# The output of a retention chunk: packed 64-wide matmuls against zero-padded full ones

## The chip, the core and the metric

The kernel runs on one core of a Trainium2 chip. The metric is device time in microseconds of one execution, the median of several. The core's engines run at the same time and meet at semaphores: TensorE (PE in the profile; PEld is its weight load), VectorE (DVE), ScalarE (ACT), GpSimd (POOL) and SyncE (SP), which issues the transfers.

## The reference, cut to what matters

The program is a decoder trunk of two layers over 1024 tokens and 1024 channels. In each layer four token mixers run side by side, their results are projected, gated and summed, and a channel mixer follows (dense in layer 0, eight experts in layer 1). The change touches one of the token mixers, the chunkwise retention, with 4 heads of 64 channels and 8 chunks of 128 tokens:

```python
scores = jnp.einsum('bnihd,bnjhd->bnhij', qc, kc) * decay
o_inner = jnp.einsum('bnhij,bnjhd->bnihd', scores, vc)
kv_chunk = jnp.einsum('bnjhd,bnjhe->bnhde', kc * k_decay[:, :, None], vc)
def step(state, kv_n):
    return state * chunk_decay + kv_n, state
_, prev = lax.scan(step, init, kv_chunk.transpose(1, 0, 2, 3, 4))
o_cross = jnp.einsum('bnihd,bnhde->bnihe', qc * q_decay[:, :, None], prev)
o = head_layer_norm((o_inner + o_cross).reshape(B, S, H, dk), ret_g)
```

For each chunk and head, the output is the decayed scores times the values of the chunk, plus the decayed queries times a 64x64 state that the chunks before have left.

## The kernel before, in words

`build` runs phases one after the other, with a barrier of all engines behind each. The retention lies in `back_phase` (line 1040), once per layer. The backbone of that phase is 32 gate columns (`j`), each in two halves of 512 tokens. In each half TensorE makes 24 matmuls of the input projection (lines 259 to 261: three products of the high and low parts of two operands split in two) and two f32 matmuls of a branch projection (line 1314, 128x512, which the trace shows as four records, since an f32 matmul is shown as two). ScalarE takes the sigmoid of the first result (line 1352), and VectorE multiplies and sums (lines 1430 to 1436). For each column SP loads 512 KB of weights (line 1118), ScalarE rounds them to the high part (`round_w`, line 1344) and GpSimd forms the low part (`rest_w`, line 1162); both are double buffered.

The other mixers are cut into pieces that hang behind the halves: after half number `g = 2j + half` each engine calls its own `beside(g)`. This is an order written out by hand. TensorE's `beside` is a slot between the last line 1314 matmul of a half and the first line 259 matmul of the next. The retention's chunks fill the slots g = 11 to 27. At an odd step `2c + 11` TensorE runs `r_chunk_in(c)` (line 1208: four transposes of keys and values), and then `r_chunk_out(c - 1)` (line 1240). At the step behind it runs `r_chunk_kv(c)` (line 1220, not for the last chunk) and `r_chunk_scores(c)` (line 1230). So 8 outputs and 7 key-value products fall in each layer. Heads 2t and 2t+1 lie in rows 0 to 63 and 64 to 127 of tile t.

- `r_chunk_kv`: for each head a matmul of 128 rows and 64 columns of weights (`kd`) with 64 columns of values (`vt`), into a column half of bank 4. The trace marks the tile form as `128*64`.
- `r_chunk_scores`: for each head a matmul of the form `64*128`.
- `r_chunk_out`: for each head a `128*64` matmul with the values as weights and the decayed scores (`pr`) streamed (line 1249) and, from the second chunk on, a `64*64` matmul with the state as weights and the decayed queries (`qd`) streamed (line 1252), which adds to the same place of bank 5. A `drain` of TensorE (line 1254) then raises the semaphore `o`.

ScalarE copies the transposed values out (line 1371) and the finished output (line 1374, waits for `o`). VectorE forms `kd` (`r_keys`, line 1487), and in `r_scores` the new state (line 1496, two instructions over 128 rows), `qd` (line 1502) and the decayed scores (line 1505). The waits of `r_chunk_out` are for `pr`, `qd`, the state, and the copy of the output before.

Of the kernel before, what the change touches and what calls it, by code (L numbers as in the profile page):

```python
# [22 lines left out]
F32 = mybir.dt.float32  # L23
# [4 lines left out]
ALU = mybir.AluOpType  # L28
# [1011 lines left out]
def back_phase(nc, m, a, l):  # L1040
# [21 lines left out]
    r_sine = [m.place(f"r_sine{l}{b}", [P, S], F32, R + (128 + 4 * b) * KB) for b in range(2)]  # L1062
    pr = [m.place(f"rt_p{l}{b}", [P, 2, 2 * P], F32, R + (88 + 2 * b) * KB) for b in range(2)]
    kd = [m.place(f"rt_kd{l}{b}", [P, MIX], F32, R + (92 + b) * KB) for b in range(2)]
    vt = [m.place(f"rt_vt{l}{b}", [P, MIX], F32, R + (94 + b) * KB) for b in range(2)]
    qd = [m.place(f"rt_qd{l}{b}", [P, 2, P], F32, R + (144 + b) * KB) for b in range(2)]
    state = [m.place(f"rt_state{l}{b}", [P, 2, HD], F32, R + 140 * KB + 512 * b) for b in range(2)]
    out = m.place(f"rt_out{l}", [P, 2, S], F32, R + 128 * KB)
    r_sq = [m.place(f"rt_sq{l}{h}", [P, 2, HALF], F32, at) for h, at in enumerate((m.Z0, R + 96 * KB))]
    r_rstd = [m.place(f"rt_rstd{l}{h}", [P, 2, HALF], F32, at) for h, at in enumerate((m.Z0 + 4 * KB, R + 100 * KB))]  # L1070
# [17 lines left out]
    with phase(nc, "raw0", "raw1", "br0", "br1", "hi_ready", "lo_ready", "halves", "prods", "sig", "gated", "summed", "m_hi", "m_lo",  # L1088
               "x_in0", "x_in1", "added", "stored", "next_in", "x_squared", "x_piled", "x_summed", "x_root",
               "gelu", "g_squared", "g_summed", "g_root", "g_inv", "g_normed", "g_turned", "vt_in", "mixed", "biased", "y2",  # L1090
               "q_in", "k_in", "v_load", "g_in", "r_turned", "cosed", "sined", "rotated", "kv_turned", "kd_in", "v_in", "kv", "state", "qd",
               "scored", "decayed", "o", "o_in", "mean", "centred", "r_squared", "r_summed", "r_root", "r_inv", "r_scaled", "silu", "y3",
               "ada0", "ada1", "ada_mult", "ada_sum", "ada_out", "folded") as (block, s):

# [81 lines left out]
        def _(pe):  # L1176
# [31 lines left out]
            def r_chunk_in(c):  # L1208
                if c == 0:
                    pe.wait_ge(s.rotated, 4)  # L1210
                    pe.wait_ge(s.v_load, 32)
                else:
                    pe.wait_ge(s.state, 2 * c + 1)
                    pe.wait_ge(s.decayed, c)
                for bank, src in ((4, rk), (6, rv)):
                    for t in range(2):
                        last = pe.transpose(m.ps[:, bank, P * t:P * t + P], src[:, t, P * c:P * c + P], cst[:, K_ID:K_ID + P])
                last.then_inc(s.kv_turned, 1)

            def r_chunk_kv(c):  # L1220
                pe.wait_ge(s.kd_in, c + 1)
                pe.wait_ge(s.v_in, c + 1)
                for h in range(NG):
                    rows = slice(HD * (h % 2), HD * (h % 2) + HD)
                    cols = slice(HD * h, HD * h + HD)
                    last = pe.matmul(m.ps[rows, 4, HD * (h // 2):HD * (h // 2) + HD], kd[c % 2][:, cols], vt[c % 2][:, cols],
                                     start=True, stop=True)
                last.then_inc(s.kv, 1)

            def r_chunk_scores(c):  # L1230
# [9 lines left out]
            def r_chunk_out(c):  # L1240
                pe.wait_ge(s.decayed, c + 1)
                pe.wait_ge(s.qd, c + 1)
                pe.wait_ge(s.state, 2 * c + 1)
                if c:
                    pe.wait_ge(s.o_in, c)
                for h in range(NG):
                    rows = slice(HD * (h % 2), HD * (h % 2) + HD)
                    dst = m.ps[rows, 5, P * (h // 2):P * (h // 2) + P]
                    pe.matmul(dst, vt[c % 2][:, HD * h:HD * h + HD], pr[c % 2][:, h % 2, P * (h // 2):P * (h // 2) + P],
                              start=True, stop=(c == 0), skip_group_check=True)  # L1250
                    if c:
                        pe.matmul(dst, state[c % 2][rows, h // 2, :], qd[c % 2][rows, h // 2, :], start=False, stop=True,
                                  skip_group_check=True)
                pe.drain().then_inc(s.o, 1)

            def r_block_sums(h, src, sem):
                for t in range(2):
# [81 lines left out]
        def _(act):  # L1339
# [18 lines left out]
            def beside(g):  # L1358
                if g < 2:
                    act.wait_ge(s.g_summed, g + 1)  # L1360
                    act.activation(g_rstd[g][:, :], pair(g), ACT.Sqrt, bias=cst[:, K_EPS:K_EPS + 1], scale=1.0 / HD).then_inc(s.g_root, 1)
                elif g < 4:
                    act.wait_ge(s.g_turned, g - 1)
                    act.activation(flat(g_vt[g - 2]), pair(g - 2), ACT.Copy).then_inc(s.vt_in, 1)
                elif CHUNK0 <= g <= CHUNK0 + 2 * ST and (g - CHUNK0) % 2 == 0:
                    c = (g - CHUNK0) // 2
                    if c < ST:
                        act.wait_ge(s.kv_turned, c + 1)
                        if c >= 2:
                            act.wait_ge(s.o, c - 1)  # L1370
                        act.activation(vt[c % 2][:, :], m.ps[:, 6, 0:MIX], ACT.Copy).then_inc(s.v_in, 1)
                    if c:
                        act.wait_ge(s.o, c)
                        act.activation(out[:, :, P * (c - 1):P * c], m.ps[:, 5, 0:MIX].rearrange("p (t n) -> p t n", t=2),
                                       ACT.Copy).then_inc(s.o_in, 1)
                elif RNORM0 <= g < RNORM0 + 2:
                    h = g - RNORM0
                    act.wait_ge(s.centred, h + 1)
                    act.activation(r_sq[h][:, :, :], out[:, :, toks[h]], ACT.Square).then_inc(s.r_squared, 1)
                elif RNORM0 + 2 <= g < RNORM0 + 4:  # L1380
                    h = g - RNORM0 - 2
                    act.wait_ge(s.r_summed, h + 1)
                    act.activation(flat(r_rstd[h]), pair(h), ACT.Sqrt, bias=cst[:, K_EPS:K_EPS + 1], scale=1.0 / HD).then_inc(s.r_root, 1)
                    if h == 1:
                        act.wait_ge(s.g_in, 32)
                        act.activation(flat(rg), flat(rg), ACT.Silu).then_inc(s.silu, 1)
# [36 lines left out]
        def _(dve):  # L1423
# [56 lines left out]
            def r_keys(c):  # L1480
                if c == 0:
                    dve.memset(state[0][:, :, :], 0.0).then_inc(s.state, 1)
                    dve.wait_ge(s.sined, 4)
                dve.wait_ge(s.kv_turned, c + 1)
                if c >= 2:
                    dve.wait_ge(s.kv, c - 1)
                dve.tensor_tensor(kd[c % 2][:, :], m.ps[:, 4, 0:MIX], cst[:, K_KDEC:K_KDEC + MIX], ALU.mult).then_inc(s.kd_in, 1)

            def r_scores(c):
                if c < ST - 1:  # L1490
                    dve.wait_ge(s.kv, c + 1)
                    dve.wait_ge(s.state, 2 * c + 1)
                    if c:
                        dve.wait_ge(s.o, c)
                    for t in range(2):
                        dve.scalar_tensor_tensor(out=state[(c + 1) % 2][:, t, :], in0=state[c % 2][:, t, :], scalar=cst[:, K_CD + t:K_CD + t + 1],
                                                 in1=m.ps[:, 4, HD * t:HD * t + HD], op0=ALU.mult, op1=ALU.add).then_inc(s.state, 1)
                if c >= 2:
                    dve.wait_ge(s.o, c - 1)
                if c == 0:  # L1500
# [1091 lines left out]
```

## Time and profile before

| | us |
|---|---|
| median of 3 runs | 5506.73 |
| lowest and highest | 5505.9, 5511.57 |
| the profiled execution: span from first to last instruction | 5506.5 |
| TensorE busy in it | 5251.4 |

The profiled execution and the median differ by 0.2 us. In a timeline row, "x8" means that eight records in a row are merged, and the length is from the first one's start to the last one's end; the bracket at the end is the engine's idle time before the row and what ended it. Matmul records overlap, since a record's end lies behind the start of the next, so the distance of two starts is what a record costs.

### The profile page before, as it was taken

The numbers are of one execution on the slowest core, as the hardware profiler recorded it, in microseconds if no ns is written. First come the engines' busy times: TensorE is split into PE (matmuls) and PEld (weight loads), VectorE is DVE, ScalarE is ACT, GpSimd is POOL, SyncE is SP. The second block draws the span as 40 slices with busy tenths as digits, with TensorE's granted clock in tenths as the row PEclk, the third lists the DMA queues.
The fourth block names the chain that finished last, engine by engine and source line by source line (L and its number), as shares of the span: only waits on it lengthen the run. The fifth ranks groups of instructions, "written<-read, shape, count | busy, mean of one in ns | idle before, by whom it ended". The sixth has DMA issues, their size and how long they took to land. (4 is left out here: it accounts for less than half of the span.)

```text
span 5506.5 us, 71366 instructions
## 1 busy us (share of the span) xinstructions
PE 5251.4 (95%) x29584; PEld 4415.1 (80%) x29585; DVE 2747.0 (50%) x2536; ACT 1809.8 (33%) x1615; POOL 754.9 (14%) x329
## 2 busy tenths in 40 slices
PE   7999999999999899999995999999999999999995
PEld 5677667778788767766774999989899999998985
DVE  7335247443624632523334545445575457854566
ACT  3113121132222221412123333334463336643354
POOL 1411111134444332021111000000000000000001
PEclk9999999999999999999998999999999999999997
DMA  5211124323635612021125555556695559965578
GB/s 180 80 54 41 42 75 113 124 88 107 196 98 146 187 60 71 16 62 42 48 95 187 189 194 194 189 177 213 206 329 190 192 195 315 360 209 193 188 249 306
DMA packets 810438, 853.72 MB, mean 155 GB/s; under 512 B 19250, under 2 KB 732082, under 8 KB 809906
## 3 DMA queue, kind: packets, MB, share of 16 engines
q1 hardware_dynamic: 802274, 820.18, 45.8%
q0 software_dynamic: 4608, 16.78, 0.8%
q10 hardware_dynamic: 3408, 14.68, 0.8%
q8 instruction: 106, 1.74, 0.1%
q14 instruction: 42, 0.34, 0.0%
HBM read 793.90 MB, written 57.67 MB: 155 GB/s over the span
## 5 line engine op out<-in xcount | busy, mean ns | idle before, releaser
L259 PE MATMUL banks<-h_hi,w_hi 128*128 128x512 f32 x2432 | 994.3, 409 | 55.2 <-DVE h_lo L739 24.7
L259 PE MATMUL banks<-e_x_hi,e_w_hi 128*128 128x256 f32 x3584 | 1015.4, 283 | 9.7 <-DVE e_w_lo L2269 9.7
L260 PE MATMUL banks<-e_x_lo,e_w_hi 128*128 128x256 f32 x3584 | 1014.9, 283 | 0.0
L261 PE MATMUL banks<-e_x_hi,e_w_lo 128*128 128x256 f32 x3584 | 1014.9, 283 | 0.0
L260 PE MATMUL banks<-h_lo,w_hi 128*128 128x512 f32 x2432 | 956.4, 393 | 0.0
L261 PE MATMUL banks<-h_hi,w_lo 128*128 128x512 f32 x2432 | 956.1, 393 | 0.0
L2269 DVE TENSOR_TENSOR e_w_lo<-e_raw,e_w_hi 128x2048 fp32r<-128x2048 f32 x340 | 764.0, 2285 | 190.3 <-ACT e_w_hi L2207 190.3
L2207 ACT ACTIVATE e_w_hi<-e_raw 128x2048 fp32r<-128x2048 f32 x340 | 647.1, 1911 | 498.8 <-PE banks L261 488.1
L259 PEld LDWEIGHTS banks<-e_x_hi,e_w_hi 128*128 128x128 f32 x3584 | 688.9, 192 | 11.1 <-DVE e_w_lo L2269 10.9
L260 PEld LDWEIGHTS banks<-e_x_lo,e_w_hi 128*128 128x128 f32 x3584 | 688.9, 192 | 0.2
L261 PEld LDWEIGHTS banks<-e_x_hi,e_w_lo 128*128 128x128 f32 x3584 | 688.8, 192 | 0.0
L259 PEld LDWEIGHTS banks<-h_hi,w_hi 128*128 128x128 f32 x2432 | 462.2, 190 | 205.9 <-issue 72.5
L260 PEld LDWEIGHTS banks<-h_lo,w_hi 128*128 128x128 f32 x2432 | 463.4, 191 | 103.5 <-issue 13.2
L261 PEld LDWEIGHTS banks<-h_hi,w_lo 128*128 128x128 f32 x2432 | 462.2, 190 | 100.1
L2414 DVE TENSOR_TENSOR e_w_lo<-e_raw,e_w_hi 128x2048 fp32r<-128x2048 f32 x168 | 382.4, 2290 | 252.2 <-ACT e_w_hi L2214 252.1
L2214 ACT ACTIVATE e_w_hi<-e_raw 128x2048 fp32r<-128x2048 f32 x168 | 321.9, 1916 | 372.2 <-PE banks L261 371.3
L259 PE MATMUL banks<-e_w_hi,e_hid_hi 128*128 128x512 f32 x1120 | 436.8, 390 | 0.0
L261 PE MATMUL banks<-e_w_hi,e_hid_lo 128*128 128x512 f32 x1120 | 435.8, 389 | 0.0
L260 PE MATMUL banks<-e_w_lo,e_hid_hi 128*128 128x512 f32 x1120 | 435.8, 389 | 0.0
L2391 DVE TENSOR_TENSOR e_act<-e_act,banks 128x512 f32<-128x512 f32 (+1 forms) x168 | 100.5, 598 | 572.3 <-PE banks L261 572.3
L253 POOL TENSOR_TENSOR w_lo<-w_raw,w_hi 128x1024 fp32r<-128x1024 f32 (+1 forms) x136 | 324.0, 2383 | 448.1 <-ACT w_hi L248 448.1
L2498 POOL DMA_INDIRECT c_ya<-y_scratch,slot x8 | 12.8, 1594 | 2499.5 <-issue 2473.2
(311 smaller groups left out, 7153.8 us busy)
## 6 DMA issues: line engine op xcount, KB each, us to landing
e_raw<-in_moe_w_dram SPq DMA_DIRECT2D x510, 1024.0 KB, 5.9
w_raw<-in_ffn_w_dram SPq DMA_DIRECT2D x120, 512.0 KB, 3.9
w_raw<-in_w_in_dram SPq DMA_DIRECT2D x108, 512.0 KB, 4.0
f_ada_raw<-in_ada_w_dram SPq DMA_DIRECT2D x48, 512.0 KB, 4.9
g_ada_raw<-in_ada_w_dram SPq DMA_DIRECT2D x32, 512.0 KB, 4.1
e_io<-row_scratch SPq DMA_DIRECT2D x13, 1024.0 KB, 7.5
x_scratch<-x_res SPq DMA_DIRECT2D x24, 512.0 KB, 2.7
row_scratch<-stage SPq DMA_DIRECT2D x24, 512.0 KB, 2.6
```

What stands on the lines that cost most here:

```text
L253: pool.tensor_tensor(m.w_lo[b][:, 0:kt, :], m.w_raw[b][:, 0:kt, :], m.w_hi[b][:, 0:kt, :].bitcast(F32), ALU.subtract).then_inc(s.lo_ready, 1)
L259: pe.matmul(out, wh, rh, start=first, stop=False)
L260: pe.matmul(out, wh, rl, start=False, stop=False)
L261: return pe.matmul(out, wl, rh, start=False, stop=last)
L2207: act.activation(flat(w_hi[u]), flat(raw[n % RING]), ACT.Copy).then_inc(s.hi_ready, 1)
L2214: act.activation(flat(w_hi[c % 4]), flat(raw[n % RING]), ACT.Copy).then_inc(s.hi_ready, 1)
L2269: eng.tensor_tensor(flat(w_lo[u]), flat(raw[n % RING]), flat(w_hi[u]).bitcast(F32), ALU.subtract).then_inc(lo_sem[u], 1)
L2391: dve.tensor_tensor(act_t[h][:, 0:width], act_t[h][:, 0:width], m.ps[:, 2 + h, 0:width], ALU.mult).then_inc(s.hid, 1)
L2414: dve.tensor_tensor(flat(w_lo[c % 4]), flat(raw[n % RING]), flat(w_hi[c % 4]).bitcast(F32), ALU.subtract).then_inc(s.lo2, 1)
L2498: pool.indirect_dma_start(dst[:, :], None, a.y_rows[0:SLOTS, :], bass.IndirectOffsetOnAxis(ap=m.slot[:, t, q:q + 1].bitcast(U32), axis=0)) ...
```

## The change

The values tile `vt` gets the shape [128, 2, 3, 64]: for each pair of heads the values of the first, a block of zeros, and the values of the second. Blocks 0 and 1 are then the first head's values padded on the right, blocks 1 and 2 the second's padded on the left, and blocks 0 and 2 (`0:3:2`) are the values of both. The state becomes [128, 2, 128]: for each pair two 64x64 blocks on the diagonal and zeros beside them. So `r_chunk_kv` becomes two full matmuls (of whose results the two off-diagonal blocks are not used), and `r_chunk_out` becomes, for each pair, two full matmuls of padded values and one of the state, all three summed into all 128 rows of bank 5. The `drain` goes, and the last matmul raises `o`. VectorE makes the state in four instructions of 64 rows instead of two of 128, and clears the second state tile and the two zero blocks once per layer, with a semaphore `padded` for that. Two tiles move to another address.

```diff
--- before.py
+++ after.py
@@ -1062,9 +1062,9 @@
     r_sine = [m.place(f"r_sine{l}{b}", [P, S], F32, R + (128 + 4 * b) * KB) for b in range(2)]
     pr = [m.place(f"rt_p{l}{b}", [P, 2, 2 * P], F32, R + (88 + 2 * b) * KB) for b in range(2)]
     kd = [m.place(f"rt_kd{l}{b}", [P, MIX], F32, R + (92 + b) * KB) for b in range(2)]
-    vt = [m.place(f"rt_vt{l}{b}", [P, MIX], F32, R + (94 + b) * KB) for b in range(2)]
+    vt = [m.place(f"rt_vt{l}{b}", [P, 2, 3, HD], F32, R + at * KB) for b, at in enumerate((94, 142))]
     qd = [m.place(f"rt_qd{l}{b}", [P, 2, P], F32, R + (144 + b) * KB) for b in range(2)]
-    state = [m.place(f"rt_state{l}{b}", [P, 2, HD], F32, R + 140 * KB + 512 * b) for b in range(2)]
+    state = [m.place(f"rt_state{l}{b}", [P, 2, P], F32, R + (140 + b) * KB) for b in range(2)]
     out = m.place(f"rt_out{l}", [P, 2, S], F32, R + 128 * KB)
     r_sq = [m.place(f"rt_sq{l}{h}", [P, 2, HALF], F32, at) for h, at in enumerate((m.Z0, R + 96 * KB))]
     r_rstd = [m.place(f"rt_rstd{l}{h}", [P, 2, HALF], F32, at) for h, at in enumerate((m.Z0 + 4 * KB, R + 100 * KB))]
@@ -1088,7 +1088,7 @@
     with phase(nc, "raw0", "raw1", "br0", "br1", "hi_ready", "lo_ready", "halves", "prods", "sig", "gated", "summed", "m_hi", "m_lo",
                "x_in0", "x_in1", "added", "stored", "next_in", "x_squared", "x_piled", "x_summed", "x_root",
                "gelu", "g_squared", "g_summed", "g_root", "g_inv", "g_normed", "g_turned", "vt_in", "mixed", "biased", "y2",
-               "q_in", "k_in", "v_load", "g_in", "r_turned", "cosed", "sined", "rotated", "kv_turned", "kd_in", "v_in", "kv", "state", "qd",
+               "q_in", "k_in", "v_load", "g_in", "r_turned", "cosed", "sined", "rotated", "kv_turned", "kd_in", "v_in", "padded", "kv", "state", "qd",
                "scored", "decayed", "o", "o_in", "mean", "centred", "r_squared", "r_summed", "r_root", "r_inv", "r_scaled", "silu", "y3",
                "ada0", "ada1", "ada_mult", "ada_sum", "ada_out", "folded") as (block, s):
 
@@ -1210,7 +1210,7 @@
                     pe.wait_ge(s.rotated, 4)
                     pe.wait_ge(s.v_load, 32)
                 else:
-                    pe.wait_ge(s.state, 2 * c + 1)
+                    pe.wait_ge(s.state, 4 * c + 1)
                     pe.wait_ge(s.decayed, c)
                 for bank, src in ((4, rk), (6, rv)):
                     for t in range(2):
@@ -1220,11 +1220,9 @@
             def r_chunk_kv(c):
                 pe.wait_ge(s.kd_in, c + 1)
                 pe.wait_ge(s.v_in, c + 1)
-                for h in range(NG):
-                    rows = slice(HD * (h % 2), HD * (h % 2) + HD)
-                    cols = slice(HD * h, HD * h + HD)
-                    last = pe.matmul(m.ps[rows, 4, HD * (h // 2):HD * (h // 2) + HD], kd[c % 2][:, cols], vt[c % 2][:, cols],
-                                     start=True, stop=True)
+                for t in range(2):
+                    last = pe.matmul(m.ps[:, 4, P * t:P * t + P].rearrange("p (b n) -> p b n", b=2), kd[c % 2][:, P * t:P * t + P],
+                                     vt[c % 2][:, t, 0:3:2, :], start=True, stop=True)
                 last.then_inc(s.kv, 1)
 
             def r_chunk_scores(c):
@@ -1240,18 +1238,19 @@
             def r_chunk_out(c):
                 pe.wait_ge(s.decayed, c + 1)
                 pe.wait_ge(s.qd, c + 1)
-                pe.wait_ge(s.state, 2 * c + 1)
+                pe.wait_ge(s.state, 4 * c + 1)
                 if c:
                     pe.wait_ge(s.o_in, c)
-                for h in range(NG):
-                    rows = slice(HD * (h % 2), HD * (h % 2) + HD)
-                    dst = m.ps[rows, 5, P * (h // 2):P * (h // 2) + P]
-                    pe.matmul(dst, vt[c % 2][:, HD * h:HD * h + HD], pr[c % 2][:, h % 2, P * (h // 2):P * (h // 2) + P],
-                              start=True, stop=(c == 0), skip_group_check=True)
+                else:
+                    pe.wait_ge(s.padded, 3)
+                for t in range(2):
+                    dst = m.ps[:, 5, P * t:P * t + P]
+                    for b in range(2):
+                        last = pe.matmul(dst, vt[c % 2][:, t, b:b + 2, :].rearrange("p b n -> p (b n)"), pr[c % 2][:, b, P * t:P * t + P],
+                                         start=(b == 0), stop=(b == 1 and c == 0))
                     if c:
-                        pe.matmul(dst, state[c % 2][rows, h // 2, :], qd[c % 2][rows, h // 2, :], start=False, stop=True,
-                                  skip_group_check=True)
-                pe.drain().then_inc(s.o, 1)
+                        last = pe.matmul(dst, state[c % 2][:, t, :], qd[c % 2][:, t, :], start=False, stop=True)
+                last.then_inc(s.o, 1)
 
             def r_block_sums(h, src, sem):
                 for t in range(2):
@@ -1368,7 +1367,8 @@
                         act.wait_ge(s.kv_turned, c + 1)
                         if c >= 2:
                             act.wait_ge(s.o, c - 1)
-                        act.activation(vt[c % 2][:, :], m.ps[:, 6, 0:MIX], ACT.Copy).then_inc(s.v_in, 1)
+                        act.activation(vt[c % 2][:, :, 0:3:2, :], m.ps[:, 6, 0:MIX].rearrange("p (t b n) -> p t b n", t=2, b=2),
+                                       ACT.Copy).then_inc(s.v_in, 1)
                     if c:
                         act.wait_ge(s.o, c)
                         act.activation(out[:, :, P * (c - 1):P * c], m.ps[:, 5, 0:MIX].rearrange("p (t n) -> p t n", t=2),
@@ -1480,6 +1480,10 @@
             def r_keys(c):
                 if c == 0:
                     dve.memset(state[0][:, :, :], 0.0).then_inc(s.state, 1)
+                    dve.memset(state[1][:, :, :], 0.0).then_inc(s.padded, 1)
+                    dve.wait_ge(s.rotated, 4)
+                    for b in range(2):
+                        dve.memset(vt[b][:, :, 1, :], 0.0).then_inc(s.padded, 1)
                     dve.wait_ge(s.sined, 4)
                 dve.wait_ge(s.kv_turned, c + 1)
                 if c >= 2:
@@ -1489,12 +1493,18 @@
             def r_scores(c):
                 if c < ST - 1:
                     dve.wait_ge(s.kv, c + 1)
-                    dve.wait_ge(s.state, 2 * c + 1)
+                    dve.wait_ge(s.state, 4 * c + 1)
                     if c:
                         dve.wait_ge(s.o, c)
+                    else:
+                        dve.wait_ge(s.padded, 3)
                     for t in range(2):
-                        dve.scalar_tensor_tensor(out=state[(c + 1) % 2][:, t, :], in0=state[c % 2][:, t, :], scalar=cst[:, K_CD + t:K_CD + t + 1],
-                                                 in1=m.ps[:, 4, HD * t:HD * t + HD], op0=ALU.mult, op1=ALU.add).then_inc(s.state, 1)
+                        for b in range(2):
+                            rows, cols = slice(HD * b, HD * b + HD), slice(HD * b, HD * b + HD)
+                            dve.scalar_tensor_tensor(out=state[(c + 1) % 2][rows, t, cols], in0=state[c % 2][rows, t, cols],
+                                                     scalar=cst[rows, K_CD + t:K_CD + t + 1],
+                                                     in1=m.ps[rows, 4, P * t + HD * b:P * t + HD * b + HD],
+                                                     op0=ALU.mult, op1=ALU.add).then_inc(s.state, 1)
                 if c >= 2:
                     dve.wait_ge(s.o, c - 1)
                 if c == 0:
```

## Rows read from the trace of the kernel before

**Rows 1.** The page, part 1: span, and TensorE's busy time and its share of it.

```profile
span 5506.5 us, 71366 instructions
PE 5251.4 (95%) x29584; PEld 4415.1 (80%) x29585; DVE 2747.0 (50%) x2536; ACT 1809.8 (33%) x1615; POOL 754.9 (14%) x329
```

**Rows 2.** Waits of the retention stage, layer 0, 579 to 740 us: total, times, longest.

```profile
POOL w_lo L1162 <- ACT w_hi L1344: 139.0, 9, 17.0
PE banks L259 <- issue: 1.9, 8, 0.2
```

**Rows 3.** Windows: stretch, length, busy time of each engine, granted clock, DMA share, GB/s.

```profile
611.00:627.00 16.00, 15.77 (x78) 10.42 (x78) 3.72 (x8) 2.91 (x5) 2.39 (x1) 1.00 0.16 43
2593.40:2816.80 223.40, 223.40 (x869) 163.11 (x868) 80.31 (x83) 41.05 (x63) 37.28 (x16) 1.00 0.21 60
```

**Rows 4.** Timeline of TensorE, slot with no added work; columns: start, length, engine, line.

```profile
773.50 1.45 PE L1314 MATMUL banks<-ys,w_br 128*128 128x512 f32 x3
...
775.02 0.40 PE L260 MATMUL banks<-h_lo,w_hi 128*128 128x512 f32 x1
```

**Rows 5.** Timeline of TensorE, slot with chunk 3's transposes and chunk 2's output, layer 0.

```profile
631.29 1.02 PE L1314 MATMUL banks<-ys,w_br 128*128 128x512 f32 x2
...
632.67 0.43 PE L1249 MATMUL banks<-rt_p,rt_vt 128*64 128x128 f32 x2
633.04 0.43 PE L1252 MATMUL banks<-rt_qd,rt_state 64*64 64x128 f32 x2
...
635.87 0.47 PE L259 MATMUL banks<-h_hi,w_hi 128*128 128x512 f32 x1 [0.23 <-issue]
636.17 0.40 PE L260 MATMUL banks<-h_lo,w_hi 128*128 128x512 f32 x1
```

**Rows 6.** Timeline of TensorE, slot with chunk 0's transposes alone, layer 0.

```profile
577.90 1.88 PE L1314 MATMUL banks<-ys,w_br 128*128 128x512 f32 x4
...
580.28 0.39 PE L260 MATMUL banks<-h_lo,w_hi 128*128 128x512 f32 x1
```

**Rows 7.** Timeline of TensorE, slot with chunk 1's transposes and chunk 0's output, layer 0.

```profile
594.80 1.02 PE L1314 MATMUL banks<-ys,w_br 128*128 128x512 f32 x2
...
596.19 0.66 PE L1249 MATMUL banks<-rt_p,rt_vt 128*64 128x128 f32 x8
...
597.40 0.40 PE L260 MATMUL banks<-h_lo,w_hi 128*128 128x512 f32 x1
```

**Rows 8.** Timeline of TensorE, slot with chunk 1's key-value products and scores, layer 0.

```profile
603.08 1.45 PE L1314 MATMUL banks<-ys,w_br 128*128 128x512 f32 x3
...
605.82 0.40 PE L260 MATMUL banks<-h_lo,w_hi 128*128 128x512 f32 x1
```

**Rows 9.** Timeline of TensorE, slot with chunk 7's scores alone, layer 0.

```profile
719.79 1.02 PE L1314 MATMUL banks<-ys,w_br 128*128 128x512 f32 x2
...
721.72 0.39 PE L260 MATMUL banks<-h_lo,w_hi 128*128 128x512 f32 x1
```

**Rows 10.** Timeline of TensorE, latent attention: a chain of six full f32 matmuls, layer 0.

```profile
391.98 1.50 PE L958 MATMUL banks<-prob_t,v_ones 128*128 128x128 f32 x12
393.32 0.39 PE L932 MATMUL banks<-qk 96*128 96x128 f32 x2
```

**Rows 11.** Line 958: times of one weight load and of one matmul record, ns, min/median/max.

```profile
L958 PEld LDWEIGHTS banks<-prob_t,v_ones x576: 186/192/337, 377.5 to 2288.6; 128*128 128x128 f32 x192
L958 PE MATMUL banks<-prob_t,v_ones x576: 274/275/421, 377.6 to 2288.7; 128*128 128x128 f32 x192
```

**Rows 12.** Timeline of VectorE beside chunks 0 and 2, layer 0.

```profile
580.54 0.17 DVE L1482 MEMSET rt_state<- 128x128 f32 x1
...
625.34 0.47 DVE L1496 SCALAR_TENSOR_TENSOR rt_state<-rt_state,const,banks 128x64 f32<-128x64 f32 x2
...
626.06 0.68 DVE L1505 TENSOR_TENSOR rt_p<-banks,const 128x512 f32<-128x512 f32 x1
```

**Rows 13.** Timeline of ScalarE and of GpSimd beside chunk 2, layer 0.

```profile
613.41 0.38 ACT L1371 ACTIVATE rt_vt<-banks 128x256 f32<-128x256 f32 x1 [1.56 <-PE banks L1217]
...
617.72 2.39 POOL L1162 TENSOR_TENSOR w_lo<-w_raw,w_hi 128x1024 fp32r<-128x1024 f32 x1 [17.00 <-ACT w_hi L1344]
```

## The prediction

> **What bounds the kernel now.** I read the page first: TensorE is busy for 95% of the span, so a change that frees other engines alone is worth nothing, and one that shortens TensorE's work is worth what it takes off, if nothing else steps in [rows 1]. Next the waits of the stage around the change: GpSimd waits 139 us for work that itself waits for TensorE, while TensorE's only idle time is 1.9 us in 8 pieces, one behind each output's drain [rows 2]. The windows say the same: 15.77 of 16.00 us busy during a chunk, at the full granted clock (1.00, the upper level, 2.4 GHz) [rows 3]. So in this stage time is the sum of what TensorE issues, and the timeline shows what each piece costs.
>
> I measure a slot from the start of the last line 1314 record to the first line 260 record behind it. Line 1314 records start 0.43 us apart (a row of three is 0.43 us longer than a row of two) [rows 4, 5]. In a half with nothing added the last one starts at 773.50 + 0.86 = 774.36, and line 260 follows at 775.02: 0.66 us is the empty slot [rows 4]. The others less 0.66:
> - chunk in alone: 579.19 to 580.28, 0.43 us [rows 6]
> - chunk in and a first chunk's output: 595.23 to 597.40, 1.51 us; the output is 1.08 [rows 7]
> - chunk in and a later chunk's output: 631.72 to 636.17, 3.79 us; the output is 3.36 [rows 5]
> - key-value products and scores: 603.94 to 605.82, 1.22 us [rows 8]
> - scores alone, on a slot that also begins behind full matmuls: 720.22 to 721.72, 0.84 us; so the key-value products are 0.38 [rows 9]
>
> The later output is what stands out. Its 16 records cost 3.36 us; the first chunk's 8, which are all of one tile form, cost 1.08. In the later ones lines 1249 and 1252 alternate, `128*64` against `64*64`, and each pair of records starts 0.36 to 0.37 us behind the one before (632.67, 633.04) [rows 5]: 8 such steps are 2.9 us. The rest is the entry into the form, and the 0.23 us idle behind the drain [rows 5].
>
> **The change part by part.** The pattern is the same in both layers and for all chunks: 14 later outputs, 2 first ones, 14 key-value products.
>
> *What goes*, all on TensorE's path: 14 x 3.36 + 2 x 1.08 + 14 x 0.38 = 47.0 + 2.2 + 5.3 = 54.5 us. The drains' idle time is in it (16 x 0.23 = 3.7 us).
>
> *What comes.* A later output is six full f32 matmuls, 12 records, with three matmuls summed into one place. The trace holds just that: line 958 in the latent attention, full tiles, 128 columns streamed, f32, a new weight tile for each, summed in one bank. Its 12 records take from 391.98 to 393.32, 1.34 us, 0.112 us a record [rows 10]. A first output is 8 records, 0.89 us. A key-value product is 4 records, 0.45 us. No tile form changes at the entry or inside; the scores behind it still pay theirs, in the 0.84 us that were measured behind full matmuls. Together 14 x 1.34 + 2 x 0.89 + 14 x 0.45 = 18.8 + 1.8 + 6.3 = 26.8 us, from 168 + 16 + 56 = 240 records.
>
> In the key-value product the streamed values lie in two pieces with a gap. No row shows a matmul with such an operand. Lower bound 0.112 a record, as without a gap; upper bound twice that, if the gap halves the reading, 56 x 0.112 = 6.3 us more. I take 0.112, since the pieces are 64 elements long, nearest to the rows of line 958.
>
> *VectorE.* Four state updates of 64 rows and 64 columns instead of two of 128 rows. The two now take 0.47 us as a pair [rows 12]; two more cost at least 0 and at most as much again, 0.47 us a chunk. The decayed scores end at 626.06 + 0.68 = 626.74, and TensorE reads them at 632.67 [rows 5, 12]: 5.9 us of cover. Without it, all of the 0.5 us would stand on the path, 14 x 0.47 = 6.6 us. The clears sit ahead of chunk 0's `kd`, which the key-value product reads one half later, some 8 us (597.40 to 605.82) [rows 7, 8]; one clear of 128 elements is 0.17 us [rows 12], so the larger first clear and three more are at most 0.17 + 0.34 + 2 x 0.17 = 0.85 us. The new waits are for VectorE's own earlier rotation and clears, and nothing else hangs behind them: cost nothing. No transfer is added and no queue is passed.
>
> *ScalarE.* Its copy of the values now writes with a gap: 0.38 us before, between that and twice that after; it ends by 614.2 at worst, and its reader runs in the next slot, a half of 8 us later [rows 13]. The copy of the output starts about 2 us earlier with the rest, then the rounding and GpSimd's low part. The low part is ready at 620.1, and its column begins at 635.9 [rows 5, 13]: 15 us of cover, less 2. The weight loads start that much earlier; with the transfers at 0.16 of their time [rows 3] they meet nothing.
>
> *What is late next?* Nothing. In layer 1, halves with no added work follow each other from 2593 to 2817 us with TensorE busy for 223.40 of 223.40 us [rows 3]; there a half is shorter than any half of this stage will be, and the loads, the rounding, the low part and the gating all keep up.
>
> **Sum:** 54.5 - 26.8 = 27.7 us less. The profiled span is 5506.5 us and the median 5506.73, 0.2 us apart, so I set the time at 5506.7 - 27.7 = 5479.0 us, 0.5% less. In general the time is 5452.2 + 240 r, where r is the cost of one record; equal to before at r = 0.227 us. A measurement of this kernel can tell about 0.2% (11 us) from no change, and that needs r below 0.18 or above 0.27.
>
> **The rivals.**
>
> *The pause is not of the tile form.* Perhaps a matmul that adds to a place just written waits for it, or the weight load sets the pace. Then r stays at the present 0.36 / 2 = 0.18, or is the 0.19 us that a full weight load lasts [rows 5, 11]: 5495 to 5498 us. For it: lines 1249 and 1252 do write the same place. Against it: line 958 does so too, with full weight loads of 0.19 us, at 0.112. Chance 0.06.
>
> *Slower: weight loads no longer overlap.* In tiles a load may go on beside a matmul in another part of the array; with full tiles each record might cost its load and its stream, r = 0.19 + 0.112 = 0.30, in every output and key-value slot: 5452.2 + 72.5 = 5525 us. It decides from r = 0.227 on. The same row of line 958 speaks against it: loads and matmuls of full tiles overlap there. Chance 0.02. The Trainium skill, "TensorE: Matmul & The Clock Gate", Part 3, says that weight loads overlap with running matmuls only where the row groups differ; by that rule alone this would be the result. The trace disagrees, 0.112 us a record against a load of 0.19 [rows 10, 11].
>
> *Packing is lost and the pauses stay.* The first chunk's 8 records in 0.66 us, with a record's length of 0.27 taken off, start 0.056 us apart, twice as densely as full ones [rows 7, 11]. If the zeros only double the stream and the rest of each slot remains, a later output gains 1.34 - 0.90 = 0.44 us, a first one 0.44, a key-value product 0.07: 6.2 + 0.9 + 1.0 = 8.1 us more, 5514.8 us. Against it: in the later outputs the packed pace isn't reached at all, because the forms alternate. Chance 0.02. The Trainium skill, "TensorEngine Tiling (Array Packing)", Overview, states the rule behind this: for dimensions of up to 64, two tiles side by side give up to twice the speed. The first chunk's row agrees with it, the later ones don't show it.
>
> *Another wait takes its place.* VectorE or a weight load becomes the bound and TensorE idles for what it gained: about 5507 us. Against it the covers above. Chance 0.04.
>
> **How the numbers follow.** The forecast has the remaining 0.86. Its own spread: the gap in the key-value operand (+6.3 us) and the spread of the runs shown (5505.9 to 5511.57, about 5 us) make 5490 above; below, a record can't be much under 0.107 (128 columns at a quarter of line 1314's 0.43 us), 1 us less, and with the runs' spread 5472. The first rival lies outside; the range holds a little over 8 in 10. Faster by over 0.2%: 0.86 and half of the first rival, 0.89. Within 0.2%: the other half, the lost packing and the new wait, 0.09. Slower: 0.02.
>
> **What would show it.** Right: 12 records of one form in a later output, starts 0.112 us apart, line 260 then 1.34 us (not 3.36) behind an empty slot with chunk in; no idle time ahead of line 259; key-value slots 0.07 us longer; everything behind the stage 14 us earlier in each layer. Wrong: record starts at 0.18 us or more in the full form, TensorE idle ahead of the output's matmuls with VectorE as the releaser, a granted clock under 1.00 in the stage, or a gain in the stage that the later phases give back.

## The result and the profile after

The changed kernel takes 5501.13 us (5496.81 to 5511.3, 20 runs) against 5512.88 us (5505.1 to 5523.36, 20 runs) of the kernel before beside it: ratio 0.9979, interval 0.9973 to 0.9986, or 11.8 us less. The profiled executions stand 10.8 us apart, 5495.7 to 5506.5. The forecast was 27.7 us less; the time lies above its range of 5472 to 5490 us.

The page of the kernel after, parts 1 and 3; the last line is a DMA queue, with packets, MB and share:

```profile
span 5495.7 us, 71162 instructions
...
PE 5231.8 (95%) x29472; PEld 4420.9 (80%) x29473; DVE 2760.1 (50%) x2570; ACT 1809.8 (33%) x1615; POOL 756.4 (14%) x329
...
q14 instruction: 100, 0.81, 0.0%
```

TensorE is busy for 19.6 us less than in [rows 1], and yet the span is only 10.8 us shorter. The odd line is the last: queue 14 brings, as the times of its packets below show, VectorE's own program, in packets of 8192 bytes, and has 100 of them. The page of the kernel before has 42:

```profile
q14 instruction: 42, 0.34, 0.0%
```

**The stage first.** Timeline of TensorE in the kernel after, layer 0: the slot with a first output, one with key-value products and scores, and one with a later output:

```profile
594.26 1.88 PE L1313 MATMUL banks<-ys,w_br 128*128 128x512 f32 x4
...
597.54 0.39 PE L260 MATMUL banks<-h_lo,w_hi 128*128 128x512 f32 x1
...
602.80 1.88 PE L1313 MATMUL banks<-ys,w_br 128*128 128x512 f32 x4
...
604.51 0.61 PE L1224 MATMUL banks<-rt_vt,rt_kd 128*128 128x128 f32 x4
...
606.03 0.40 PE L260 MATMUL banks<-h_lo,w_hi 128*128 128x512 f32 x1
...
612.15 1.02 PE L1313 MATMUL banks<-ys,w_br 128*128 128x512 f32 x2
...
613.44 0.61 PE L1249 MATMUL banks<-rt_p,rt_vt 128*128 128x128 f32 x4
613.89 0.39 PE L1252 MATMUL banks<-rt_qd,rt_state 128*128 128x128 f32 x2
614.11 0.61 PE L1249 MATMUL banks<-rt_p,rt_vt 128*128 128x128 f32 x4
614.56 0.39 PE L1252 MATMUL banks<-rt_qd,rt_state 128*128 128x128 f32 x2
614.70 0.48 PE L259 MATMUL banks<-h_hi,w_hi 128*128 128x512 f32 x1
615.01 0.39 PE L260 MATMUL banks<-h_lo,w_hi 128*128 128x512 f32 x1
```

Measured as in the prediction, from the start of the last line 1313 record to the first line 260: a later output goes from 612.15 + 0.43 to 615.01, 2.43 us, less the empty slot's 0.66 and the chunk's 0.43 that is 1.34 us, in place of 3.36 [rows 5]. The first output: 594.26 + 1.29 to 597.54, 1.99 - 1.09 = 0.90 us in place of 1.08 [rows 7]. Key-value products and scores: 602.80 + 1.29 to 606.03, 1.94 us against 1.88 [rows 8]. An output has one tile form throughout, 0.112 us a record (six records from 613.44 to 614.11), and no idle time ahead of line 259. The windows below show the stage fuller than [rows 3]: 16.00 of 16.00 us. The other slots of both layers measure the same within 0.03 us, so the stage gives 14 x 2.02 + 2 x 0.18 - 14 x 0.06 = 27.8 us. When the experts of layer 1 begin, the kernel after is ahead by 2994.1 - 2964.5 = 29.6 us; in this execution TensorE ran at the lower clock level (1.2 GHz) for 149 us until then and in that of before for 154, which may be the other 2 us.

**Then the expert phase**, which the change does not touch: items of up to 256 tokens, each with gate, up and down weights of one expert, in a loop on every engine (on VectorE line 2430, with one path for items of up to 128 tokens and another for wider ones). Windows of the kernel after: a stretch of retention, and the expert phase from its first matmul to its last; columns as in [rows 3]:

```profile
611.00:627.00 16.00, 16.00 (x79) 12.07 (x79) 4.55 (x10) 2.91 (x5) 2.40 (x1) 1.00 0.17 43
2964.50:5417.30 2452.80, 2421.38 (x17111) 2282.62 (x17112) 1414.60 (x1020) 1087.71 (x706) 0.00 (x0) 1.00 0.67 226
```

The expert phase of the kernel before:

```profile
2994.10:5430.90 2436.80, 2415.03 (x17112) 2278.70 (x17112) 1414.83 (x1020) 1087.44 (x706) 0.00 (x0) 1.00 0.67 228
```

The same instructions take 16.0 us more, 9.65 of it as TensorE's idle time (31.42 against 21.77). The waits of this phase, from 50 us behind its beginning to its end, in the kernel after (total, times, longest) say who is late:

```profile
DVE e_act L2401 <- issue: 41.5, 5, 8.3
PE banks L259 <- DVE e_w_lo L2279: 22.2, 19, 1.8
PE banks L2333 <- DVE e_act L2401: 2.9, 8, 0.5
```

and in the kernel before, where the first of them is missing:

```profile
PE banks L259 <- DVE e_w_lo L2269: 13.6, 10, 1.6
PE banks L2323 <- DVE e_act L2391: 1.9, 4, 0.5
```

Five times VectorE stands for 8.3 us with "issue" as the reason: nothing that another engine owes it. Timeline of VectorE in the kernel after, at the end of one pass of the loop and the beginning of the next:

```profile
3213.32 4.49 DVE L2279 TENSOR_TENSOR e_w_lo<-e_raw,e_w_hi 128x2048 fp32r<-128x2048 f32 x2 [2.19 <-ACT e_w_hi L2217]
3226.16 0.69 DVE L2401 TENSOR_TENSOR e_act<-e_act,banks 128x512 f32<-128x512 f32 x1 [8.35 <-issue]
```

The same place in the kernel before:

```profile
3242.57 4.49 DVE L2269 TENSOR_TENSOR e_w_lo<-e_raw,e_w_hi 128x2048 fp32r<-128x2048 f32 x2 [2.19 <-ACT e_w_hi L2207]
3247.65 0.69 DVE L2391 TENSOR_TENSOR e_act<-e_act,banks 128x512 f32<-128x512 f32 x1 [0.59 <-PE banks L261]
```

The engine is idle from 3217.81 to 3226.16. The trace has two jumps of VectorE's program here, the first while the last instruction of the pass still runs, each with a code packet behind it: the jump back to the loop's head at 3215.21, a packet at 3218.3, the program's next instruction at 3220.30 (5.1 us); the branch into the path for wide items at 3221.23, a packet at 3224.0, the next instruction at 3225.95 (4.7 us). In the kernel before the same two jumps, at 3244.46 and 3245.69, have no packet behind them and take 0.3 us each. In the expert phase of the kernel after 60 packets begin on queue 14: 5 in its first 100 us, 55 behind that. In the kernel before 5 begin, the last at 3085 us, and then none until 5473. Compared matmul by matmul with an experiment that loads nothing again either (e2 below), TensorE loses 0.5 to 0.7 us in each of five passes for wide items, 2.8 us, and nothing in two more, which follow a narrow one; 2.4 to 2.7 us in each of four passes for narrow ones, 9.9 us; and behind two of these it runs at the lower clock level for 3.4 us each, 1.5 us lost at a time. That is 15.7 us, the whole difference of 2452.8 and 2437.1.

**Behind the experts** the kernel after takes 78.4 us to its end, the kernel before 75.6. A packet begins at 5427.0 us, and VectorE, done at 5428.58, begins the next stage only 3.15 us later. In the kernel after:

```profile
5431.73 1.76 DVE L2538 TENSOR_SCALAR c_diag<-const,small 128x128 f32<-128x128 f32 x8 [3.15 <-PEq L132]
```

in the kernel before:

```profile
5443.02 1.77 DVE L2528 TENSOR_SCALAR c_diag<-const,small 128x128 f32<-128x128 f32 x8 [0.86 <-PEq L132]
```

So 29.6 - 16.0 - 2.8 = 10.8 us. What remained to be shown is why a loop that nobody touched loads its program again and again.

The change gives VectorE 34 more instructions ahead of that loop (a layer: 14 state updates and 3 clears), 2446 instead of 2412 in the built program; those of ScalarE, GpSimd and SyncE keep their counts. The loop has 294. My theory: the program comes in packets; the loop stays loaded while it touches three of them, and where it begins in a packet decides whether it touches three or four.

### The profile page after: what moved, and what is told of

Same layout as the page of the kernel before. It is cut to its first block and busy times, and to the rows that moved or that the text cites. A ratio compares the mean times of both kernels' runs of the same rounds, so it can differ in the third digit from the quotient of the medians.

```text
span 5495.7 us, 71162 instructions
## 1 busy us (share of the span) xinstructions
PE 5231.8 (95%) x29472; PEld 4420.9 (80%) x29473; DVE 2760.1 (50%) x2570; ACT 1809.8 (33%) x1615; POOL 756.4 (14%) x329
```

## The experiments

The first question was whether the 34 instructions do it by themselves. The kernels e1, e2 and e6 to e11 add instructions that do nothing but raise a semaphore for which nobody waits, in one place of each layer. **e1** is the kernel before with 34, 17 in each layer (the semaphore "pad" is new):

```
                 dve.tensor_tensor(kd[c % 2][:, :], ...).then_inc(s.kd_in, 1)
+                if c == 2:
+                    for _ in range(17):
+                        dve.sem_inc(s.pad, 1)
```

> The kernel before with 34 empty VectorE instructions (17 per layer) in the retention stage, where VectorE is idle for some 10 us; TensorE's program is the one before. The change adds exactly 34 instructions to VectorE's program. Theory, code position: 34 instructions move VectorE's loop of the expert phase so that its code no longer stays loaded, each of the 12 passes loads code again, and TensorE waits. Then everything up to 2990 us is as before, the expert phase is about 15 us longer, queue 14 shows some 50 more code packets, and the time is 1.002 to 1.0035 of before. Rival, timing: the expert phase of the changed kernel is slower because it starts at another moment or the clock dips by chance. Then this kernel is as before, within 2 us in the expert phase, with no more code packets.

Measured: 5533.85 us against 5513.16, ratio 1.0037 (1.0023 to 1.005): 34 empty instructions cost 20.7 us (13 to 28 by the interval). Queue 14, expert phase and VectorE's wait for issue in its trace:

```profile
q14 instruction: 100, 0.81, 0.0%
```

```profile
2991.00:5444.40 2453.40, 2421.83 (x17111) 2282.61 (x17112) 1414.47 (x1020) 1087.75 (x706) 0.00 (x0) 1.00 0.67 226
```

```profile
DVE e_act L2394 <- issue: 41.6, 5, 8.3
```

These are the lines of the kernel after, in a kernel that has nothing else of the change. Its span is 15.4 us longer than that of the kernel before: 16.6 in the expert phase and 1.9 behind it, less 3.1 ahead of it.

**e2** is the kernel after with 94 such instructions (the same edit, 47 in a layer), so that the loop lies 128 instructions later than before the change.

> The changed kernel with 94 more empty VectorE instructions (47 per layer), so that VectorE's program is 128 instructions longer than before, one code packet of 8192 bytes at 64 bytes an instruction. Theory, code position: the loop of the expert phase lies again as it did before relative to the packets, the repeated code packets go, the expert phase takes what it took before, and the whole gain of about 28 us stands: 0.9945 to 0.9955 of before, span about 5478 us. Rival, timing: the expert phase stays as slow as in the changed kernel, 0.998 of before. Rival, more code is slower whatever its place: slower than the changed kernel.

Measured: 5486.09 us against 5513.16, ratio 0.9951 (0.9937 to 0.9964), faster than the kernel after although it does more. The expert phase:

```profile
2970.80:5407.90 2437.10, 2415.34 (x17111) 2279.00 (x17112) 1415.01 (x1020) 1087.72 (x706) 0.00 (x0) 1.00 0.68 228
```

Queue 14 has 44 packets. Five begin in the expert phase, the last at 3062 us, in the loop's first pass, and none is loaded again. Behind the phase 75.1 us pass. With e1 this settles that the extra instructions cost by the place they move the loop to, not by their time.

**e6** is the kernel after with 40 of them (20 in a layer), 74 more than before.

> The changed kernel with 40 empty VectorE instructions (20 per layer), 74 more in all than before. The expert loop is 294 VectorE instructions, which fit three packets of 128 only where they begin in the first 91 places of a packet. Theory, the loop's cost depends on whether it touches three packets or four: it began in place 57 to 90 before (0 more is free, 34 more is not), so 74 more put it in place 3 to 36 and it is free: no repeated code packets, expert phase 2437 us, 0.995 of before. Rival, only the very place it had before is free: packets repeat, 0.998.

Measured: 5483.35 us against 5514.55, ratio 0.9943 (0.993 to 0.9957), 42 packets, none repeated; the expert phase:

```profile
2966.10:5403.20 2437.10, 2415.33 (x17112) 2279.32 (x17112) 1415.16 (x1020) 1087.70 (x706) 0.00 (x0) 1.00 0.67 228
```

This is the change as it was meant: 31.2 us less (24 to 39 by the interval, which holds the 27.7 that were forecast).

**e7** is the kernel before with 16 (8 in a layer), run once.

> The kernel before with 16 empty VectorE instructions (8 per layer). By the theory of three packets or four this is free if the loop began in place 57 to 74 and costs the same 16 us as 34 instructions if it began in place 75 to 90; nothing between. Rival, the cost grows with the number of instructions added: about half of 16 us.

Measured: 5511.17 us beside 5514.55, expert phase 2437.0 us, no packet in it behind 3089 us. So the step lies between 16 and 34 instructions.

**e8** and **e9** test the theory where it says something odd: 162 instructions more are 128 + 34 and should cost again, though 128 were free; and 74 should be free on the kernel before, though 34 are not. e8 is the kernel after with 128 (64 in a layer), e9 the kernel before with 74 (37 in a layer), each run once.

> The kernel after with 128 empty VectorE instructions (64 a layer behind chunk 2's kd), so that VectorE's expert loop lies 162 instructions later than in the kernel before. Theory (the loop's place relative to blocks of 128 instructions, 8192 bytes each, decides; 162 = 128 + 34): the expert phase is 2452 to 2454 us long again, with about 55 code packets in it on queue 14, total about 100, and the profiled span is about 5496 to 5499, 13 to 16 us over the kernel with 94. Rival (not the place in a block, but a distance below some number costs, and anything from 74 on is free): expert phase 2437 us, queue 14 about 42 to 44 packets, span 5479 to 5484.

> The kernel before with 74 empty VectorE instructions (37 a layer behind chunk 2's kd) and nothing else changed, more than twice as many as the 34 that cost 20 us. Theory (place in a block of 128): the same place as in the kernel after with 40, so the expert phase is 2437 us, queue 14 about 42 packets, span 5505 to 5509, no difference from the kernel before. Rival (each empty instruction, or what it moves, costs time by itself): 74/34 of the 15.4 us that 34 added, about 33 us more, span about 5540; or, if 34 or more always cost, expert phase 2453 us and span about 5522.

Measured: e8 has an expert phase of 2454.6 us with 55 packets behind its first 100 us and 100 in all, as the theory has it, and a span of 5503.5 us, 4.5 us above what it said. Against the kernel after 6.0 us of the span are added ahead of the experts, and 1.8 us in their phase, of which 14.5 us ran at the lower clock level in place of 11.1. e9 has 2437.2 us and 42 packets, as the theory has it; but its span is 5522.5 us, near what the rival "34 or more always cost" gave, with 16 us lost ahead of the experts, where 197 us instead of 154 ran at the lower clock level (43 us more, where the expectation of e10 says 51). One execution could not tell whether that was its clock or a price of the instructions, so both were timed, as **e10** (e9 again) and **e11** (e8 again).

> The kernel before with 74 empty VectorE instructions again, now timed in rounds. In its one look the expert phase was 2437.3 us as in the kernel before, and still the span was 16 us longer: all of it ahead of the experts, with 51 us more of the lower clock level there. If that was one execution's clock, the ratio to the kernel before is 0.999 to 1.001 and the expert phase 2437 us. If the 74 instructions cost something of their own (a longer VectorE queue in the stage, other code packets on the path), it is 1.002 to 1.004 here too, with the same stages long again.

Measured: 5515.45 us against 5517.42, ratio 1.0 (0.9991 to 1.0009), expert phase:

```profile
2994.40:5432.00 2437.60, 2415.83 (x17111) 2279.51 (x17112) 1415.08 (x1020) 1087.81 (x706) 0.00 (x0) 1.00 0.67 228
```

74 empty instructions cost nothing that can be measured, where 34 cost 20.7 us; e9's 16 us belonged to that one execution.

> The kernel after with 128 empty VectorE instructions again, timed. Place in a block of 128: expert phase 2452 to 2455 us with 55 code packets, and against the kernel before a ratio near that of the kernel after, 0.996 to 0.9995, well above the 0.9943 and 0.9951 of the kernels with 40 and 94. Rival (its one look was long by the clock alone): 0.994 to 0.9955.

Measured: 5503.62 us against 5517.42, ratio 0.998 (0.9971 to 0.999), that of the kernel after. The expert phase and VectorE's wait:

```profile
2967.60:5420.30 2452.70, 2421.29 (x17112) 2282.07 (x17112) 1414.58 (x1020) 1087.74 (x706) 0.00 (x0) 1.00 0.67 226
```

```profile
DVE e_act L2404 <- issue: 41.6, 5, 8.4
```

The six places in order: 0, 16, 74, 128 instructions later are free, 34 and 162 cost about 16 us. That agrees with a period of 128, and a loop of 294 instructions in packets of 128 touches three of them or four; a shorter period, as 64, would fit the six places too, so the 128 rests on the size of the packets. The Trainium skill, "Runtime: NRT & Kernel Launch", section "Instruction fetch mechanics", says that an engine holds a small window of its program, that the fetch ahead is sequential, and that a taken branch to a place outside the window waits for a transfer; it gives blocks of 16 KiB with 256 instructions. The branches of 5.1 and 4.7 us agree with it; VectorE's packets are half that size here, 8192 bytes, which at the page's bytes per instruction are 128 instructions. The runs decide: in blocks of 256 the places 34 and 162, which are 128 apart, could not both make a loop of 294 touch one block more.

The other three ask what the gain in the stage is made of. **e3** is the kernel before with the four products of values first and the four with the state behind them, so that the form changes once and not seven times. In this order the first pair of heads most likely keeps only the state's part of its output (argued from the order, not measured), so e3 serves for its times alone.

```
-                    if c:
-                        pe.matmul(dst, state..., start=False, stop=True, ...)
+                for h in range(NG if c else 0):
+                    pe.matmul(dst, state..., start=False, stop=True, ...)
                 pe.drain().then_inc(s.o, 1)
```

> The kernel before with the output's matmuls in another order: the four 128*64 ones of all heads first, then the four 64*64 ones; nothing padded, drain kept, VectorE's program as before. Theory, the pause belongs to a change of tile form: one change in the place of seven, eight records at 0.056 and eight at 0.056 or less, plus two entries of 0.1 and the drain's 0.23: a later output falls from 3.36 to 1.2 to 1.6 us, 25 to 30 us less in all, 0.9945 to 0.9955 of before, since VectorE's code doesn't move. Rival, narrow forms that sum into a place cost 0.18 a record in any order: no gain.

Measured: 5488.85 us, ratio 0.9954 (0.9941 to 0.9968). Timeline of TensorE, a later output:

```profile
608.40 1.88 PE L1316 MATMUL banks<-ys,w_br 128*128 128x512 f32 x4
...
610.65 0.66 PE L1249 MATMUL banks<-rt_p,rt_vt 128*64 128x128 f32 x8
611.23 0.65 PE L1254 MATMUL banks<-rt_qd,rt_state 64*64 64x128 f32 x8
612.13 0.47 PE L259 MATMUL banks<-h_hi,w_hi 128*128 128x512 f32 x1 [0.24 <-issue]
612.44 0.40 PE L260 MATMUL banks<-h_lo,w_hi 128*128 128x512 f32 x1
```

608.40 + 1.29 to 612.44, less 1.09, is 1.66 us, a little above the 1.2 to 1.6 expected: half of [rows 5] from the order alone, the same 16 records with the drain still there. The Trainium skill, "TensorEngine Tiling (Array Packing)", "Key Properties", says that a change of the tiling mode drains TensorE; e3 agrees, with (3.36 - 1.66) / 6 = 0.28 us for each change that went.

**e4** is the kernel before without the drain: the last matmul raises the semaphore.

```
-                pe.drain().then_inc(s.o, 1)
+                last.then_inc(s.o, 1)
```

> The kernel before without the drain alone: the last matmul of an output raises the semaphore. Theory, the drain's idle time is a cost of its own: 16 x 0.23 = 3.7 us less, 0.9993 of before, and no idle time ahead of line 259. Rival, TensorE has to empty there anyway to change back from the narrow form: the 0.23 us stays as a later start of the full matmul, and the time is as before.

Measured: 5507.18 us against 5513.16, ratio 0.9989 (0.998 to 0.9998). Timeline of TensorE, a later output:

```profile
630.27 1.88 PE L1314 MATMUL banks<-ys,w_br 128*128 128x512 f32 x4
...
635.73 0.39 PE L260 MATMUL banks<-h_lo,w_hi 128*128 128x512 f32 x1
```

630.27 + 1.29 to 635.73, less 1.09, is 3.08 us for the output: 0.28 us shorter, 16 x 0.28 = 4.5 us in all.

**e5** takes both without any padding, in an order that keeps each sum whole: values, values, the four state products, values, values, the second pair opening its sums with the state. VectorE's program is that of the kernel before.

```
+                for t, state_first in ((0, False), (1, True)):
+                    for part in (("s", "v") if state_first else ("v", "s")) if c else ("v",):
+                        lead = c == 0 or (part == "s") == state_first
...
+                last.then_inc(s.o, 1)
```

> The kernel before with the output's matmuls by pairs of heads and no drain, nothing padded, VectorE's program as before: two 128*64, four 64*64 (for the second pair the state's part comes first and starts the sum), two 128*64. Theory, the pause belongs to a change of tile form: two changes in the place of seven; the grouped order with one change cost 1.66 us a later output with the drain's 0.3 in it, one change more is about 0.2, so 1.5 to 1.65 us in the place of 3.36: about 25 us less and 0.6 for the first outputs, 0.995 to 0.996 of before, the expert phase at 2437 us. Rival, what cost time was summing into a place just written: here the second matmul into a place follows as close as two records behind the first in both pairs, so the pauses stay and the gain is a third of that at most.

Measured: 5481.74 us against 5514.55, ratio 0.9943 (0.9929 to 0.9957). Timeline of TensorE, a later output:

```profile
610.72 1.88 PE L1318 MATMUL banks<-ys,w_br 128*128 128x512 f32 x4
...
612.97 0.44 PE L1253 MATMUL banks<-rt_p,rt_vt 128*64 128x128 f32 x4
613.34 0.65 PE L1256 MATMUL banks<-rt_qd,rt_state 64*64 64x128 f32 x8
613.92 0.44 PE L1253 MATMUL banks<-rt_p,rt_vt 128*64 128x128 f32 x4
614.29 0.50 PE L259 MATMUL banks<-h_hi,w_hi 128*128 128x512 f32 x1
614.63 0.40 PE L260 MATMUL banks<-h_lo,w_hi 128*128 128x512 f32 x1
```

1.53 us for the output, against 1.34 with full matmuls: of the 2.02 us that the change takes off a later output, 1.83 come without padding. It keeps the packed key-value products and leaves VectorE alone, and the whole comes out the same as e6.

Both orders also move the second matmul into a place further behind the first (two matmuls in e5, four in e3, next to it before). That summing next to each other does not cost by itself is shown for full tiles, in the kernel after: three matmuls into one place, 0.112 us a record. For narrow tiles of one form no run separates the two.

## Why the prediction was wrong

- *What goes and what comes on TensorE*: right. A later output measured 1.34 us (1.34 forecast), a first one 0.90 (0.89), the key-value slot 0.06 more (0.07). The operand with a gap costs nothing extra: the lower bound was the one. All slots together give 27.8 us where 27.7 were forecast, so the agreement isn't one of errors that cancel; the experts begin 29.6 us earlier, and 28.0 in e6.
- *The pause is of the tile form*: right as far as the runs go; e3 and e5 get most of it back with the same records in another order, and full tiles sum into one place without it.
- *VectorE's extra instructions, ScalarE's copy, the clears*: hidden in the stage, as forecast; TensorE never waits there. But this step priced the instructions by their running time alone. **This is the step that failed.** That they move everything behind them in VectorE's program, and with it the expert loop, was not in the sum: 16.0 us there and 2.8 behind, and e1, e2, e6, e10 and e11 show that it is the place alone.
- *"What is late next? Nothing"*: right for the stage, which is all that [rows 3] could show; wrong for the kernel. VectorE is late at the loop's jumps, the first of them (3215 us) some 700 us behind layer 1's last output (2521 us).
- *The rivals*: "Another wait takes its place" named VectorE, but as a bound in the stage that gives everything back; what happened is a wait elsewhere that gives back 18.8 of 29.6 us. The other three did not happen: r measured 0.112. The last line of what would show it wrong, a gain that the later phases give back, is what the profile showed.

Still open: the exact place of the step between 16 and 34 instructions, and how many packets VectorE holds. That three stay loaded and four do not is only argued, from the six places and the size of the packets.

## What to carry over

Where a kernel has a loop on the chip, instructions added or removed ahead of it on the same engine move its place in the program: count the code packets in the profile of before and after, and if they rose, shift the loop with a few empty instructions before giving up a change. When small tiles of two forms alternate on TensorE, try another order of the same matmuls first; here that took as much off as the rewrite, with nothing added on other engines. A gain is to be measured at the point behind the stage as well as at the end, since the two may differ by more than half, here 29.6 us against 10.8.

## What the runs showed that I had not expected

Empty instructions cost by the place to which they move a loop, and not by their number: 34 of them 1.0037 in time, 74 of them 1.0. A jump whose target must be loaded holds VectorE's program for 4.7 to 5.4 us in the expert loop, against 0.3 us where nothing is loaded, while TensorE loses 0.5 to 0.7 us in most passes for wide items and 2.4 to 2.7 us in one for narrow items; that the narrow ones have less work to cover it is argued, not shown. A drain on TensorE in front of a signal for another engine costs 0.28 us more than the signal on the last matmul.
